# Fourier columns 1, 2 and first-MLP columns 2, 3 loaded as pairs of 1024 columns, accumulators emptied ahead of the next high part

## The diff under test

The same bytes come in another layout. Fourier columns 0 and 1, and first-MLP columns 1 and 2 (counted from 0), come as 256 rows by 1024 columns (`column_pair`, pieces of 4 KB), so that one load holds one half of each of two columns. The order of the halves follows: the two columns of a pair alternate half by half. Their splits read and write two blocks of 512 columns (`ring`, `raw_blocks`). In the Fourier product ScalarE now empties a finished column before it makes the next high part. For the MLP the places of the exchanges, block transposes and takes in the order are moved. `raw_blocks`, `ring` and the tables `EIGHT`, `FRONT` are as before.

```diff
--- before.py
+++ after.py
@@ -89,15 +89,23 @@
             [(c, j) for c in (2, 3) for j in range(4)]
 DOWN_ORDER = [(NC + c, 2 * j + part) for c, j in OUT_ORDER for part in range(2)]
 QUARTER_ORDER = [(c, hh) for c in range(NC) for hh in range(HALVES)] + DOWN_ORDER
-FIRST_ORDER = [(c, hh) for half in range(2) for c in range(UP_FIRST) for hh in range(4 * half, 4 * half + 4)] + \
+FIRST_ORDER = [pair for half in range(2) for pair in
+               [(0, hh) for hh in range(4 * half, 4 * half + 4)] +
+               [(c, hh) for hh in range(4 * half, 4 * half + 4) for c in (1, 2)]] + \
               [(c, hh) for c in range(UP_FIRST, NC) for hh in range(HALVES)] + DOWN_ORDER
 FIRST_CHUNKS = [(c, hh // 2) for c, hh in FIRST_ORDER[::2]]
+FNET_ORDER = [(c, hh) for hh in range(HALVES) for c in range(2)] + [(c, hh) for c in (2, 3) for hh in range(HALVES)]
+FNET_ENDS = {FNET_ORDER.index((c, HALVES - 1)): c for c in range(NC)}
+FIRST_EXCHANGES = {12: 0, 14: 1, 17: 2, 19: 3}
+FIRST_PAIRS = {y // 2: hh for y, (c, hh) in enumerate(FIRST_ORDER) if c == 1}
+PAIRED = {y for y, (c, _) in enumerate(FNET_ORDER) if c < 2} | \
+         {NC * HALVES + y for y, (c, _) in enumerate(FIRST_ORDER) if c in (1, 2)}
 QUARTER_CHUNKS = [(c, hh // 2) for c, hh in QUARTER_ORDER[::2]]
 FIRST_BANK = (0, 2, 4, 2, 0, 2, 0, 2)
 FIRST_UP_ENDS = [FIRST_ORDER.index((c, HALVES - 1)) for c in range(NC)]
 UP_ENDS = [QUARTER_ORDER.index((c, HALVES - 1)) for c in range(NC)]
-FIRST_TAKES = {y + d: c for c, (y, d) in enumerate(zip(FIRST_UP_ENDS, (5, 6, 7, 6)))}
-FIRST_BLOCKS = {y + d: c for c, (y, d) in enumerate(zip(FIRST_UP_ENDS, (0, 1, 2, 0)))}
+FIRST_TAKES = {y + d: c for c, (y, d) in enumerate(zip(FIRST_UP_ENDS, (5, 5, 9, 6)))}
+FIRST_BLOCKS = {y + d: c for c, (y, d) in enumerate(zip(FIRST_UP_ENDS, (0, 0, 4, 1)))}
 TAKES = {y + 6: c for c, y in enumerate(UP_ENDS)}
 EXCHANGED_BEHIND = 6
 EARLY_UP = sum(unit == UP for unit, _ in FRONT)
@@ -417,7 +425,13 @@
                 else:
                     chunk(w2, q * D + j * 4 * P, (step - NC) * CW)
 
+            def column_pair(w, hh, first):
+                load(w[2 * hh * P:2 * (hh + 1) * P, first:first + 2 * CW].rearrange("(k p) n -> p k n", p=P), 2)
+
             def first_chunk(ch):
+                if ch in FIRST_PAIRS:
+                    column_pair(w_mlp_in, FIRST_PAIRS[ch], CW)
+                    return
                 c, j = FIRST_CHUNKS[ch]
                 mlp_chunk(w_mlp_in, w_mlp_out, 0, QUARTER_CHUNKS.index((c, j)))
 
@@ -439,7 +453,9 @@
             for n, (unit, k) in enumerate(FRONT):
                 if n == 2:
                     eng.wait_ge(vec_in, 16 * 8)
-                if unit == FNET:
+                if unit == FNET and k < HALVES:
+                    column_pair(fnet_w, k, 0)
+                elif unit == FNET:
                     chunk(fnet_w, k % 4 * 4 * P, k // 4 * CW)
                 elif unit == UP:
                     first_chunk(k)
@@ -453,9 +469,8 @@
                     chunk(w_mlp_in, (pos - 30) * 4 * P, D)
                 if pos in MOD_FIRST:
                     mod_tile(G2, MOD_FIRST.index(pos))
-                for c, y in enumerate(FIRST_UP_ENDS):
-                    if pos + 2 == y // 2 + EXCHANGED_BEHIND - 1:
-                        exchange(c, SYNC_GROUPS)
+                if pos + 2 in FIRST_EXCHANGES:
+                    exchange(FIRST_EXCHANGES[pos + 2], SYNC_GROUPS)
             def up_chunk(w1, e, m):
                 load(w1[bass.ds(2 * m * P, 2 * P), bass.ds(e * 2 * CW, 2 * CW)]
                      .rearrange("(k p) n -> p k n", p=P), 2)
@@ -886,21 +901,20 @@
             turn_shift()
             eng.wait_ge(dft_low, FG)
             eng.wait_ge(shift_added, 1)
-            for c in range(NC):
-                if c >= 2:
+            for y, (c, hh) in enumerate(FNET_ORDER):
+                ch = y // 2
+                if c >= 2 and hh == 0:
                     eng.wait_ge(summed, c - 1)
-                for hh in range(HALVES):
-                    ch = 4 * c + hh // 2
-                    if ch == 4 * NC - 1 and hh % 2 == 0:
-                        eng.wait_ge(mod_cols, 3)
-                        bias_rows(SC2A)
-                    if hh % 2 == 0:
-                        t.c["raw"] = AT[FNET, ch]
-                    half(2 * (c % 2), hh, h_high, h_low)
-                    if hh % 2 and ch == GATE_ROWS:
-                        last_read(G1)
-                        sum_partitions_to_rows(G1)
-                t.add("summed")
+                if ch == 4 * NC - 1 and y % 2 == 0:
+                    eng.wait_ge(mod_cols, 3)
+                    bias_rows(SC2A)
+                if y % 2 == 0:
+                    t.c["raw"] = AT[FNET, ch]
+                half(2 * (c % 2), hh, h_high, h_low)
+                if y % 2 and ch == GATE_ROWS:
+                    last_read(G1)
+                    sum_partitions_to_rows(G1)
+            t.add("summed", NC)
             for r in range(ROWS_ON_PE):
                 mod_tile(SC2A, r)
             last_read(SH2A, HALVES - 1)
@@ -1138,8 +1152,12 @@
                     eng.wait_ge(raw_loaded[slot], t.arrived())
                 if h >= LEAD or t.q is not None:
                     eng.wait_ge(half_used, t.at("high", 1 - LEAD))
-                eng.activation(w_high[:, h % LEAD, :], raw[:, slot, (h % 2) * 2 * CW:(h % 2 + 1) * 2 * CW],
-                               ACT.Copy).then_inc(high_ready, 1)
+                if h in PAIRED:
+                    eng.activation(ring(w_high, h % LEAD, 2), raw_blocks(slot, EIGHT, h % 2), ACT.Copy)\
+                       .then_inc(high_ready, 1)
+                else:
+                    eng.activation(w_high[:, h % LEAD, :], raw[:, slot, (h % 2) * 2 * CW:(h % 2 + 1) * 2 * CW],
+                                   ACT.Copy).then_inc(high_ready, 1)
                 t.add("high")
                 if h % 2:
                     t.add("raw")
@@ -1423,16 +1441,17 @@
             for _ in range(LEAD):
                 fnet_high()
             for y in range(NC * HALVES):
-                if y < NC * HALVES - LEAD:
-                    fnet_high()
-                if y % HALVES == 7:
-                    c = y // HALVES
-                    t.add("done", 8)
+                if y in FNET_ENDS:
+                    c = FNET_ENDS[y]
+                    t.c["done"] = y + 1
                     t.add("summed")
                     eng.wait_ge(half_used, t.c["done"])
                     for tt in range(TT):
                         last = eng.activation(acc[:, tt, c * CW:(c + 1) * CW], lin(c)[:, tt, :], ACT.Copy)
                     last.then_inc(summed, 1)
+                if y < NC * HALVES - LEAD:
+                    fnet_high()
+                if y in FNET_ENDS:
                     step_squares(acc, c, t.c["summed"])
             root()
             residual_squares()
@@ -1637,8 +1656,13 @@
                 slot = t.c["raw"] % RAW
                 piece = slice((h % 2) * 2 * CW, (h % 2 + 1) * 2 * CW)
                 eng.wait_ge(high_ready, t.at("low", 1))
-                eng.tensor_tensor(w_low[:, h % LEAD, :], raw[:, slot, piece], w_high[:, h % LEAD, :].bitcast(f32),
-                                  ALU.subtract).then_inc(raw_used if h % 2 else low_first, 1)
+                done = raw_used if h % 2 else low_first
+                if h in PAIRED:
+                    eng.tensor_tensor(ring(w_low, h % LEAD, 2), raw_blocks(slot, EIGHT, h % 2),
+                                      ring(w_high, h % LEAD, 2).bitcast(f32), ALU.subtract).then_inc(done, 1)
+                else:
+                    eng.tensor_tensor(w_low[:, h % LEAD, :], raw[:, slot, piece], w_high[:, h % LEAD, :].bitcast(f32),
+                                      ALU.subtract).then_inc(done, 1)
                 t.add("low")
                 t.add("first", 1 - h % 2)
                 if h % 2:
```

## The program it belongs to

```python
D_MODEL, SEQ, MLP_HIDDEN = 2048, 256, 8192

def fourier_mix(h):
    B, L, D = h.shape
    hg = h.astype(F32).reshape(B, L, FNET_GROUPS, FNET_GROUP_DIM)
    return jnp.fft.fftn(hg, axes=(1, 3)).real.reshape(B, L, D).astype(h.dtype)

def sqrelu_mlp(h, w1, w2):
    return jnp.square(jax.nn.relu(h @ w1)) @ w2

# first_block, with its mixer 0
sh1, sc1, g1, sh2, sc2, g2 = jnp.split((silu_c @ w_mod[i] + b_mod[i])[:, None, :], N_MOD, axis=-1)
h_lat = modulate(rms_norm(x, norm_g[i, 0]), sh1, sc1)
y_lat = fourier_mix(h_lat) @ fnet_w_out[slot]
x = x + g1 * rms_norm(y_lat, norm_g[i, 1])
x = x + g2 * rms_norm(sqrelu_mlp(modulate(rms_norm(x, norm_g[i, 2]), sh2, sc2), w_mlp_in[i], w_mlp_out[i]), norm_g[i, 3])
# second_block: attention (stick-breaking and forgetting heads), then relu(h2 @ w_up)^2 @ w_down, then a norm
```

## Baseline

| | |
|---|---|
| time, median of 3 runs | 2056.41 us (2053.42 to 2060.05) |
| the profiled execution's own time | 2052.5 us |
| its span | 2050.7 us |
| TensorE busy | 1994.3 us (97%) |
| VectorE busy | 1543.5 us (75%) |
| ScalarE busy | 1083.0 us (53%) |
| loads of `raw`, queue q1 | 461.15 MB, 65.1% of 16 engines |

### Profiler output for the unedited kernel

One profiled execution on the slowest core, in us unless ns is written; L12 is line 12 of the kernel. 1 busy time (PEld: TensorE's weight loads), 2 busy tenths in 40 slices (PEclk: granted clock), 3 DMA queues, 4 the chain that ended last, 5 costly groups with the idle time before them and its releaser, 6 DMA issues.

```text
span 2050.7 us, 23289 instructions
## 1 busy us (share of the span) xinstructions
PE 1994.3 (97%) x8777; PEld 1618.6 (79%) x8777; DVE 1543.5 (75%) x1640; ACT 1083.0 (53%) x1381; POOL 238.8 (12%) x473
## 2 busy tenths in 40 slices
PE   3999999999999999999999999999999999999998
PEld 1777568888788888887788888888888888888887
DVE  7989876767887887867556656656697887978875
ACT  3333535544555655555666755555455655655554
POOL 0000012001103112030100100000003113031130
PEclk9999999999999999999999999999999999999999
DMA  9999998879756657575556555466656667566573
GB/s 400 405 401 376 348 376 296 302 262 316 235 190 208 232 196 232 199 267 165 179 179 199 172 193 174 157 188 211 217 195 215 223 202 231 186 207 233 195 253 116
DMA packets 201498, 488.61 MB, mean 238 GB/s; under 512 B 17680, under 2 KB 24272, under 8 KB 192304
## 3 DMA queue, kind: packets, MB, share of 16 engines
q1 hardware_dynamic: 184784, 461.15, 65.1%
q0 software_dynamic: 15440, 22.57, 3.7%
q10 hardware_dynamic: 1168, 3.46, 0.4%
HBM read 461.94 MB, written 4.19 MB: 227 GB/s over the span
## 4 chain that ended last, share of the span: by engine, by line
PE 85%; DVE 6%; DMA 6%; ACT 2%; issue 1%; ACTq 0%; DVEq 0%
PE ps L614 21%; PE ps L615 20%; PE ps L616 20%; PE ps L644 7%; PE ps L645 7%; PE ps L646 7%; DVE scr L1653 3%; DMA raw<-in_fnet_w 2%; DMA raw<-in_w_mod 2%; DVE w_low L1640 2%; DMA raw<-in_w_mlp_in 1%; DVE scr L1668 1%; ACT w_high L1141 1%; PE ps L796 0%; PE ps L755 0%
## 5 line engine op out<-in xcount | busy, mean ns | idle before, releaser
L1270 ACT ACTIVATE w_high<-raw 128x1024 fp32r<-128x1024 f32 x392 | 414.4, 1060 | 400.7 <-PE ps L616 204.8
L1843 DVE TENSOR_TENSOR w_low<-raw,w_high 128x1024 fp32r<-128x1024 f32 x392 | 477.8, 1221 | 163.3 <-ACT w_high L1270 157.1
L1640 DVE TENSOR_TENSOR w_low<-raw,w_high 128x1024 fp32r<-128x1024 f32 x320 | 386.8, 1221 | 236.3 <-ACT w_high L1141 235.7
L1141 ACT ACTIVATE w_high<-raw 128x1024 fp32r<-128x1024 f32 x320 | 333.3, 1056 | 377.4 <-PE ps L616 260.5
L614 PE MATMUL ps<-w_high,u_high 128*128 128x512 f32 x1152 | 449.9, 391 | 0.7 <-DVE u_low L2250 0.7
L616 PE MATMUL ps<-w_high,u_low 128*128 128x512 f32 x1152 | 448.8, 390 | 0.0
L615 PE MATMUL ps<-w_low,u_high 128*128 128x512 f32 x1152 | 448.8, 390 | 0.0
L614 PE MATMUL ps<-w_high,h_both 128*128 128x512 f32 x896 | 357.8, 399 | 8.0 <-DVE w_low L1640 6.4
L616 PE MATMUL ps<-w_high,h_both 128*128 128x512 f32 x896 | 351.5, 392 | 0.0
L615 PE MATMUL ps<-w_low,h_both 128*128 128x512 f32 x896 | 351.4, 392 | 0.0
L560 POOL DMA_DIRECT2D extra<-scr x384 | 187.7, 497 | 1099.8 <-DVE scr L1957 977.2
(11 more groups left out here) (236 smaller groups left out, 1784.3 us busy)
## 6 DMA issues: line engine op xcount, KB each, us to landing
raw<-in_w_mod SPq DMA_DIRECT2D x96, 1024.0 KB, 7.3
raw<-in_w_mlp_in SPq DMA_DIRECT2D x64, 1024.0 KB, 5.7
raw<-in_w_mlp_out SPq DMA_DIRECT2D x64, 1024.0 KB, 5.2
raw<-in_w_up SPq DMA_DIRECT2D x64, 1024.0 KB, 5.3
raw<-in_w_down SPq DMA_DIRECT2D x64, 1024.0 KB, 5.2
raw<-in_w_in SPq DMA_DIRECT2D x48, 1024.0 KB, 5.1
raw<-in_fnet_w SPq DMA_DIRECT2D x16, 1024.0 KB, 7.0
raw<-in_w_out SPq DMA_DIRECT2D x16, 1024.0 KB, 5.1
```

Of the source, the lines that this page charges most:

```text
L1141: eng.activation(w_high[:, h % LEAD, :], raw[:, slot, (h % 2) * 2 * CW:(h % 2 + 1) * 2 * CW], ACT.Copy).then_inc(high_ready, 1)
L1270: eng.activation(ring(w_high, h % LEAD, 1 if part == 3 else 2), raw_blocks(slot, kind, part), ACT.Copy)\
L1640: eng.tensor_tensor(w_low[:, h % LEAD, :], raw[:, slot, piece], w_high[:, h % LEAD, :].bitcast(f32), ALU.subtract).then_inc(raw_used if h ...
L1843: eng.tensor_tensor(ring(w_low, h % LEAD, count), raw_blocks(slot, kind, part), ring(w_high, h % LEAD, count).bitcast(f32), ALU.subtract). ...
```

## On the chip

About level: a run takes 0.35% more time than it did.

The changed kernel took 2064.66 us (median of 5 runs, 2061.78 to 2065.21), the kernel before 2056.41 us: a ratio of 1.0035 with a 95% interval of 1.0020 to 1.0049, so it is slower by some 7 us (0.35% of 2056.41; the two medians lie 8.25 us apart). The profiled execution took 2063.8 us, its span is 2062.0 us. Helpers stand on other lines now: the high part is L1159 (L1156 for pairs), the low part L1664 (L1661 for pairs), the eighths' low part L1867.

What follows compares the result with a forecast made beforehand. Loads were taken to bound the kernel up to about 290 us, VectorE nearly as full, and TensorE from 300 us. Twelve loads gaining 0.1 to 0.2 us each, together 1 to 2.5 us, gave 2054.0 us, between 2047 and 2061.

Steps and rivals of the forecast that it cites:

- the first-MLP schedule was judged free: First MLP: emptying a bank pair waits one high part (1.07 us), about as long again; bank 2 free before needed.
- The way to the other side: Second column's turned blocks three halves later, load queue behind them, TensorE starves some 8 us: 2065 us; slower had 0.12.
- The gain from longer pieces: Rows of 4 KB instead of 2 KB: 0.1 to 0.2 us for each of 12 loads before 290 us, together 1 to 2.5 us.
- the rate hardly hangs on the piece: Loads: 400 GB/s with 8 KB rows, 401 with about half 2 KB; 1 MB takes 2.6 us either way.
- The split costs the same on two blocks of 512 columns: Splitting: two blocks of 512 columns cost the same as one of 1024, 1221 ns at both lines.
- no work was removed: Whole kernel: the change removes no byte, no product and no element of splitting.

Runs made afterwards that it cites:

- Fourier part alone: Whole change with the first MLP's order, loads and exchange places put back as before; Fourier pairs and early emptying kept: 2056.24 us, ratio 1.0000.
- MLP part alone: Whole change with the Fourier product put back column by column, 512-column loads, high part ahead of emptying; first-MLP pairs kept: 2060.48 us, ratio 1.0021.
- column 1 emptied ahead: Whole change, with relu and square of first-MLP column 1 placed ahead of the high part that waits for a late load: 2061.27 us, ratio 1.0023.

## Looking back

### Why the prediction was wrong

**The main cause.** The change reorders the first MLP so that columns 1 and 2 end in neighbouring halves. Column 1 ends three halves later than before, but its exchange kept its place among the loads; that of column 2 was moved one place back, that of column 3 one place forward. SyncE's queue, which issues in order, stood at the exchanges of columns 1 to 3 for 29.8 us instead of 13.0 us, the weight loads behind them came late, and TensorE idled for 5.0 us in three gaps between 330 and 390 us where it had idled for none. The stretch around them (from TensorE's start of the last half before column 3 to that of the tenth half of the second product) grew from 49.0 to 55.0 us, against a measured loss of about 7 us (ratio 1.0035). Placing the three exchanges one load later, with all else of the change kept, brought the ratio to 1.0003 (0.9993 to 1.0013; the whole change timed again had 1.0031) and the standing to 13.1 us; placing them one place earlier in the old kernel made that one slower by the same measure, 1.0039 (1.0023 to 1.0054).

**The step that failed: the first-MLP schedule was judged free.** In the prediction's sum the new order of the first MLP stood at nothing; in the stretch it measured 6.0 us. The prediction took it that emptying a bank pair waits for one high part of 1.07 us and takes as long again, so that bank 2 is free in time. It priced the high part as if its data were there. In the trace of the changed kernel that high part waited 3.18 us for a load that was issued only behind the exchange of column 0 and landed after 11.29 us; the relu that empties column 1 began at 339.62 us, and TensorE waited 1.15 us for it. The profile before already had the wait, 3.15 us, at a place where it cost nothing. The gap is the smallest of the three, and it stayed (1.2 us) when the exchanges were placed one load later. The other two come from the ring of load, high part, low part, take, turning, exchange and next load, in which each engine's fixed order ties the members together. The prediction had no round time for it; it is 16 to 17 us after the change, and 13.6 to 13.8 us with the exchanges one load later. The length of a round alone doesn't decide, since before the change the exchanges lie 14.8 and 18.0 us apart without a gap; what the two kernels with moved exchanges show is that it matters which loads stand behind them.

**The way to the other side was named with the right size and held too unlikely.** The prediction's sentence on the other outcome said that the load queue would stand behind the later turned blocks of the second column and that TensorE would starve for some 8 us, to 2065 us; 2064.66 us was measured. It gave 0.12 to slower by over 0.3%. That the time met it so closely is in part luck: the gaps came to 5.0 us, and the same kernel timed again lost some 6.4 us (ratio 1.0031). That there was little slack could have been read off the profile before: the queue already stood for 5.2 us at the exchange of column 1, and a column that ends three halves later (3 x 2.7 us, from the 0.23 us of a matmul and 12 to a half) can only lengthen that.

The Trainium skill, in "DMA: Bandwidth & Descriptors", section "Anatomy of one DMA — SWDGE (gpsimd) path", says that DMA engines do not wait on semaphores and that any such wait happens on the issuing sequencer before dispatch. The section is on transfers issued by GpSimd; the traces here show the same of SyncE: in the changed kernel its queue issued nothing between 331.41 and 343.08 us, though the load next in the order needs nothing of the exchange. With the exchanges one load later that load went out 14.5 us after the exchange of column 0 instead of 25.8 us.

**The gain from longer pieces.** Forecast were 1 to 2.5 us for 12 loads, two thirds of it for the 8 of the Fourier product; none was seen. With the Fourier pairs alone the kernel took 2056.24 us against 2056.21 us, with an interval of 2 us either way, which neither shows nor rules out a gain of that size. In the packets' records of the changed kernel from 105 to 185 us a piece of 2 KB took 89 ns and one of 4 KB 169 ns, so a byte in the longer piece is cheaper by about 5%, 0.13 us on a load of 2.6 us, which is what the forecast allowed; but the third slice of the page moved 393 GB/s where it had moved 401. That the rate hardly hangs on the piece was right; the small gain on top didn't show. The same page of the Trainium skill, section "Specifications", asks for transfers of at least 512 B for the full rate; both sizes are above it, and the packet times agree, to those 5%.

**What was right.** The split costs the same on two blocks of 512 columns (1221 ns at both of its lines), and no work was removed: both profiles hold 8777 matmuls, so the difference is all idle time or clock.

**What stays open.** From the first to the last start of a half of the Fourier product TensorE took 96.8 to 98.0 us in the three profiles without Fourier pairs and 97.7 to 100.6 us in the five with them. One reading is that with two columns ending together their squares stand in front of the next high part on ScalarE; this was not tested by itself. The timed runs of the Fourier part alone bound its cost to 2 us either way, which is also about what lies between the MLP part alone (1.0021) and the whole (1.0031 to 1.0035), whose intervals overlap.

The profiles also differ ahead of the stretch: TensorE came to it 4.6 us later in the changed kernel, at 336.65 instead of 332.05 us. Of this, 3.4 us lie between the starts of the twelfth and the thirteenth half of the first MLP, 13.8 us apart instead of 10.4: TensorE waited 1.75 us there for VectorE, and then the granted clock was 0.83 from 300 to 310 us. The Fourier part alone has 12.9 us there and the MLP part alone 14.3, but the whole change with its exchanges one load later has 10.5, though its program is the same up to that point. One profile of each kernel can't tell whether the change makes this loss more likely; the timed runs show that the kernel with moved exchanges and the Fourier part alone are not slower beyond 2.7 and 2 us.

### What to carry to other kernels

In a queue that issues weight loads and small transfers in one order, a small transfer that waits for its data delays every load behind it; when a reordering makes that data later, move the transfer behind the loads that are needed soon. Before pricing a wait at one instruction's length, look in the profile before at what that instruction itself waits for, and follow the ring of in-order engines once around. Look too for waits that cost nothing yet, as the 3.15 us of the high part and the 5.2 us of the queue here: a reordering can put soon-needed work behind them.

### What the runs showed of the hardware

An exchange of eight small transfers holds SyncE's queue for 4.95 to 6.12 us in these traces, about 0.6 us for each transfer, besides the wait ahead of it. A gap of 4.73 us cost TensorE more than itself: the granted clock is 0.64 from 363 to 370 us in the old kernel with the earlier exchanges, and the first matmuls after the gap come every 0.43 us instead of 0.23, at the lower of the two levels (1.2 instead of 2.4 GHz). The half after it took 4.9 us instead of 2.7 us, which brings the loss of that stretch to 7.0 us (56.0 against 49.0). After the gap of 2.64 us in the changed kernel the granted clock of the stretch stayed 1.00; with the first-MLP part alone, after one of 2.6 us, it was 0.96 from 360 to 400 us. So gaps of nearly one length had either outcome: after 2.84 us it stayed 1.00 in the whole change timed again, after 2.85 us it was 0.66 from 385 to 395 us with column 1 emptied ahead.
